# The turned copy of a block inverse: updated by products instead of transposed at every level

### What does this kernel compute?

```python
def step(S, inp):
    r_t, w_t, k_t, v_t, kk_t, a_t = inp
    sa = jnp.einsum('bhij,bhj->bhi', S, -kk_t)
    S = (S * w_t[:, :, None, :] + sa[..., None] * (kk_t * a_t)[:, :, None, :]
         + v_t[..., None] * k_t[:, :, None, :])
    return S, jnp.einsum('bhij,bhj->bhi', S, r_t)
```

### What does the change do?

The turned inverse `Tm` is kept as a matrix of its own. Its first value comes from VectorE (`level_one`): for the first head of the pair from the plain products as they stand, for the second head from a second set of them, which TensorE writes to the other half of the partitions. At each level but the last, TensorE computes `Zt^T Tm` (`blocks(0, Zt, Tm, False)`) and VectorE subtracts it from `Tm`. The transposes and ScalarE's copies of them are gone; ScalarE's parts for the next pair follow one another without the copies between. The second head's crossed products now go to the other half of the partitions.

```diff
 # ScalarE
-            def inverse_turned(m, l):
-                act.wait_ge(s_Tt, NLEV * m + l + 1)
-                mark(A(Tm.rearrange("p (h b) t -> p h b t", h=2),
-                       bk[:, 2:4, 256:512].rearrange("p h (b t) -> p h b t", b=TT), ACT.Identity), s_Tme)
...
-                for l in range(NLEV):
-                    inverse_turned(m, l)
-                    if more:
-                        for part in (("r",), (), ("k", "wa"), ("wa2",), ("kk",))[l]:
-                            prep(m + 1, part)
+                if more:
+                    for part in ("r", "k", "wa", "kk"):
+                        prep(m + 1, part)
...
 # TensorE
             def plain_products(m):
...
-                        last = mm(bk[cp * C:(cp + 1) * C, h, t * C:(t + 1) * C], AR[v][r, 0, ch, :], Bt[r, ch * C:(ch + 1) * C],
-                                  start=True, stop=True)
+                        for x in range(1 + h):
+                            o_ = slice((cp ^ x) * C, (cp ^ x) * C + C)
+                            last = mm(bk[o_, h, x * 256 + t * C:x * 256 + (t + 1) * C], AR[v][r, 0, ch, :],
+                                      Bt[r, ch * C:(ch + 1) * C], start=True, stop=True)
...
-            def corners():
-
-                for q in range(BLK // 2):
-                    for j in range(2):
+            def blocks(bank, lhsT, rhs_, crossed):
+
+                for t in range(TT):
+                    for h in range(2):
                         for cp in range(2):
-                            yield q, j, cp, slice(j * C, (j + 1) * C), slice(cp * C, (cp + 1) * C), slice(q * C, (q + 1) * C)
+                            b, r = h * TT + t, slice(cp * C, (cp + 1) * C)
+                            x = cp ^ 1 if crossed and h else cp
+                            n, c0 = (bank + h, t * C) if crossed else (bank, b * C)
+                            last = mm(bk[x * C:(x + 1) * C, n, c0:c0 + C], lhsT[r, b, :], rhs_[r, b, :],
+                                      start=True, stop=True)
+                return last
 
             def level_z(m, l):
                 pe.wait_ge(s_Te, (NLEV + 1) * m + l + 1)
-                for q, j, cp, x, r, c in corners():
-                    last = mm(bk[x, cp, c], Mab[r, 2 * q + j, :], Tt[r, 2 * q + j, :], start=True, stop=True)
-                last.then_inc(s_Z, 1)
+                if l >= 1:
+                    pe.wait_ge(s_Tme, (NLEV - 1) * m + l)
+                blocks(0, Mab, Tt, True).then_inc(s_Z, 1)
+
+            def level_t(m, l):
                 if l == 0:
                     pe.wait_ge(s_AX, 2 * m + 2)
-                for q in range(BLK // 2):
-                    c0 = 256 + q % 2 * P
-                    last = tr(bk[:, 2 + q // 2, c0:c0 + P], Tt[:, 2 * q:2 * q + 2, :].rearrange("p b t -> p (b t)"), ident[:, :])
-                last.then_inc(s_Tt, 1)
-
-            def level_t(m, l):
                 pe.wait_ge(s_Ze, NLEV * m + l + 1)
-                pe.wait_ge(s_Tme, NLEV * m + l + 1)
-                for q, j, cp, x, r, c in corners():
-                    last = mm(bk[r, 2 + j, c], Tm[x, 2 * q + cp, :], Zt[x, 2 * q + cp, :], start=True, stop=True)
-                last.then_inc(s_T, 1)
+                blocks(2, Tm, Zt, True).then_inc(s_T, 1)
+                if l < NLEV - 1:
+                    blocks(0, Zt, Tm, False).then_inc(s_T, 1)
...
 # VectorE
             def level_one(m):
...
+                for h in range(2):
+                    last = V.scalar_tensor_tensor(Tm[:, h * TT:(h + 1) * TT, :],
+                                                  bk[:, h, h * 256:h * 256 + 256].rearrange("p (b t) -> p b t", b=TT), -1.0,
+                                                  lv1[:, 0, :].unsqueeze(1).to_broadcast([P, TT, C]), ALU.mult, ALU.mult)
+                    if h == 0:
+                        mark(last)
+                then(last, s_Te)
+                mark(V.tensor_tensor(Tm, Tm, idb, ALU.add))
...
             def level_t(m, l):
-                dve.wait_ge(s_T, NLEV * m + l + 1)
-                t4 = Tt.rearrange("p (q j) t -> p j q t", j=2)
+                n = (2 * NLEV - 1) * m + 2 * l
+                dve.wait_ge(s_T, n + 1)
+                t4 = Tt.rearrange("p (h b) t -> p h b t", h=2)
                 mark(V.tensor_tensor(t4, t4, by_head(2), ALU.subtract), s_Te)
+                if l < NLEV - 1:
+                    dve.wait_ge(s_T, n + 2)
+                    mark(V.tensor_tensor(Tm, Tm, bk[:, 0, :].rearrange("p (b t) -> p b t", b=BLK), ALU.subtract), s_Tme)
```

More of the change, by code:

```diff
@@ L124, in build @@
         lowm = cutA(C)
-        lv1 = cutA(C)
+        lv1 = cutA(2 * C).rearrange("p (a t) -> p a t", a=2)
         lvm = cutA(NLEV * C).rearrange("p (l t) -> p l t", l=NLEV)
@@ L302, in build @@
         s_T = sem("inverse_t_product")
-        s_Tt = sem("inverse_turned")
-        s_Tme = sem("inverse_turned_by_act")
+        s_Tme = sem("inverse_turned_stored")
         s_Te = sem("inverse_t_stored")
@@ L602, in prep @@
                     then(A(two(aT), pjs[1], ACT.Exp, scale=-1.0, bias=na0[:, m:m + 1]), s_ra)
-                if part == "wa2":
                     then(A(wa, wa, ACT.Ln, bias=1.0))
@@ L665, in deviations @@
                 mark(A(ysq, ysq, ACT.Exp, scale=-0.5), s_gna)
-            for part in ("r", "k", "wa", "wa2", "kk", "cum", "g", "v", "tv", "tb"):
+            for part in ("r", "k", "wa", "kk", "cum", "g", "v", "tv", "tb"):
                 prep(0, part)
@@ L1040, in turn_a @@
             def turn_a(m):
-                pe.wait_ge(s_Me, 4 * m + 4)
+                pe.wait_ge(s_Me, 5 * m + 4)
                 for t in range(TT):
@@ L1216, in turn_factors @@
                 pe.wait_ge(s_pp, 3 * PAIRS)
-                pe.wait_ge(s_Me, 4 * (PAIRS - 1) + 2)
+                pe.wait_ge(s_Me, 5 * (PAIRS - 1) + 2)
                 for q in range(6):
@@ L1854, in level_one @@
                 idb = id64.unsqueeze(1).to_broadcast([P, BLK, C])
-                then(V.scalar_tensor_tensor(Tt, MM[:, :, Q_AB, :], -1.0, lv1.unsqueeze(1).to_broadcast([P, BLK, C]),
+                then(V.scalar_tensor_tensor(Tt, MM[:, :, Q_AB, :], -1.0, lv1[:, 1, :].unsqueeze(1).to_broadcast([P, BLK, C]),
                                             ALU.mult, ALU.mult))
@@ L1860, in level_one @@
                                      bk[:, 0:2, 0:256].rearrange("p h (b t) -> p h b t", b=TT),
-                                     lowm.unsqueeze(1).unsqueeze(1).to_broadcast([P, 2, TT, C]), ALU.mult), s_Te)
+                                     lowm.unsqueeze(1).unsqueeze(1).to_broadcast([P, 2, TT, C]), ALU.mult), s_Me)
+                for h in range(2):
[6 more added lines that the diff above has]
+                mark(V.tensor_tensor(Tm, Tm, idb, ALU.add))
             def by_head(n):
@@ L1868, in level_z @@
                 mask = lvm[:, l, :].unsqueeze(1).unsqueeze(1).to_broadcast([P, 2, TT, C])
-                then(V.tensor_tensor(Zt.rearrange("p (q c) t -> p c q t", c=2), by_head(0), mask, ALU.mult), s_Ze)
+                then(V.tensor_tensor(Zt.rearrange("p (h b) t -> p h b t", h=2), by_head(0), mask, ALU.mult), s_Ze)
             def level_t(m, l):
-                dve.wait_ge(s_T, NLEV * m + l + 1)
-                t4 = Tt.rearrange("p (q j) t -> p j q t", j=2)
+                n = (2 * NLEV - 1) * m + 2 * l
+                dve.wait_ge(s_T, n + 1)
+                t4 = Tt.rearrange("p (h b) t -> p h b t", h=2)
                 mark(V.tensor_tensor(t4, t4, by_head(2), ALU.subtract), s_Te)
+                if l < NLEV - 1:
+                    dve.wait_ge(s_T, n + 2)
+                    mark(V.tensor_tensor(Tm, Tm, bk[:, 0, :].rearrange("p (b t) -> p b t", b=BLK), ALU.subtract), s_Tme)
             def inverse_products(m):
@@ L2265, in host_layout @@
     off = lambda a, b, m: (a // (2 * m) == b // (2 * m)) & (a % (2 * m) >= m) & (b % (2 * m) < m)
-    r["lv1"] = off(t, s, 1).astype(f)
+    r["lv1"] = np.stack([off(s, t, 1), off(t, s, 1)], 1).astype(f)
     r["lvm"] = np.stack([off(t, s, m) for m in LEVELS], 1).astype(f)
```

### What does the profiler show before the change?

One profiled execution on the slowest core, in us unless ns is written; L12 is line 12 of the kernel. 1 busy time (PEld: TensorE's weight loads), 2 busy tenths in 40 slices (PEclk: granted clock), 3 DMA queues, 4 the chain that ended last, 5 costly groups with the idle time before them and its releaser, 6 DMA issues.

```text
span 1136.0 us, 23888 instructions
## 1 busy us (share of the span) xinstructions
PE 1027.9 (90%) x10611; PEld 721.2 (63%) x10611; DVE 477.5 (42%) x887; ACT 326.0 (29%) x610; POOL 89.7 (8%) x136
## 2 busy tenths in 40 slices
PE   2698999999999999999998977999896899999993
PEld 0466777777776767777553435887663666665582
DVE  0694344453535454544556294101102444443104
ACT  2114222323233323223212222123222444443011
POOL 0002001110101010011101110000010001000010
PEclk8799999999999999999998968999998899999997
DMA  9502022120404030220506283210252023333001
GB/s 355 223 1 74 2 78 77 52 102 3 153 2 153 2 128 27 78 77 2 231 13 249 79 369 148 84 56 35 92 166 76 1 95 141 139 105 139 0 1 75
DMA packets 18391, 110.33 MB, mean 97 GB/s; under 512 B 7144, under 2 KB 9840, under 8 KB 12272
## 3 DMA queue, kind: packets, MB, share of 16 engines
q1 hardware_dynamic: 11024, 84.59, 19.9%
q0 software_dynamic: 2304, 20.97, 5.0%
q10 hardware_dynamic: 4960, 3.24, 1.0%
HBM read 102.27 MB, written 5.19 MB: 95 GB/s over the span
## 4 chain that ended last, share of the span: by engine, by line
PE 77%; DVE 9%; issue 3%; ACT 3%; ACTq 0%; DVEq 0%
PE pj L970 19%; PE pj L1454 7%; PE pj L1210 3%; PE pj L1503 3%; PE pj L1357 3%; PE pj L1361 2%; PE pj L1370 2%; PE bk L1080 2%; PE bk L1555 2%; PE bk L1086 2%; PE bk L1483 2%; PE bk L1093 2%; PE bk L903 2%; PE bk L1539 2%; PE bk L1540 2%
## 5 line engine op out<-in xcount | busy, mean ns | idle before, releaser
L970 PE MATMUL pj<-XM,ring 128*128 128x260 f32 x1024 | 258.7, 394 | 0.9 <-DVE XM L1790 0.9
L970 PEld LDWEIGHTS pj<-XM,ring 128*128 128x128 f32 x1024 | 183.7, 190 | 38.7 <-issue 12.1
L1454 PE MATMUL pj<-XM,ring 128*128 128x260 f32 x352 | 80.4, 392 | 0.0
L1454 PEld LDWEIGHTS pj<-XM,ring 128*128 128x128 f32 x352 | 68.7, 196 | 11.0
L1874 DVE TENSOR_TENSOR arena<-arena,bk 128x512 f32<-128x512 f32 x40 | 27.5, 688 | 76.3 <-PE bk L1093 76.3
L903 PE MATMUL bk<-ring,cT 128*9 128x512 f32 x256 | 37.0, 679 | 20.1 <-DMA ring<-in_ada 20.1
L639 ACT ACTIVATE ring<-bk 128x512 f32<-128x512 f32 x40 | 23.9, 597 | 106.7 <-PE bk L1086 106.4
L1869 DVE TENSOR_TENSOR arena<-bk,arena 128x512 f32<-128x512 f32 x40 | 27.7, 692 | 43.0 <-PE bk L1080 43.0
L845 ACT ACTIVATE arena<-bk,arena 128x128 f32<-128x128 f32 (+3 forms) x32 | 16.9, 528 | 82.5 <-DVE arena L2107 61.2
L1847 DVE TENSOR_TENSOR ring<-bk,arena 128x512 f32<-128x512 f32 x32 | 22.1, 689 | 38.7 <-PE bk L1035 38.1
L1210 PE MATMUL pj<-R,ring 128*128 128x512 f32 x64 | 34.1, 647 | 4.2 <-DVE R L1926 4.2
(11 more groups left out here) (344 smaller groups left out, 1768.6 us busy)
## 6 DMA issues: line engine op xcount, KB each, us to landing
ring<-in_ada SPq DMA_DIRECT2D x16, 2048.0 KB, 8.6
ring<-in_w_in SPq DMA_DIRECT2D x8, 2048.0 KB, 7.4
ring<-in_b_w_in SPq DMA_DIRECT2D x3, 2048.0 KB, 12.1
R<-in_xT SPq DMA_DIRECT2D x2, 2080.0 KB, 13.7
ring<-in_w_out SPq DMA_DIRECT2D x2, 2048.0 KB, 8.1
out_y<-R SPq DMA_DIRECT2D x4, 520.0 KB, 2.6
XM<-in_Sd SPq DMA_DIRECT2D x1, 2048.0 KB, 18.6
out_wkv_s<-XM SPq DMA_DIRECT2D x1, 2048.0 KB, 8.4
```

The costliest lines, as they stand in the source:

```text
L970: last = mm(pj[:, s, a, 0:HALF], w[:, e, k, :], XM[:, e, k, a * HALF:(a + 1) * HALF], start=(k == 0), stop=(k == KT - 1))
L1454: last = mm(pj[:, t % 2, a, 0:HALF], w[:, k, e * P:(e + 1) * P], H1[:, k, a * HALF:(a + 1) * HALF], start=(k == 0), stop=(k == KT - 1))
```

### How fast was the old version?

| what | value |
| --- | --- |
| time, median of 3 runs | 1139.2 us (1137.83 to 1144.76) |
| profiled execution, its time | 1137.83 us |
| profiled execution, its span | 1136.0 us |
| TensorE matmul busy | 1027.9 us, 90% |
| VectorE busy | 477.5 us, 42% |
| ScalarE busy | 326.0 us, 29% |
| mean granted TensorE clock | 0.955 |

### What was predicted before the run?

TensorE was taken to bound the loop over eight pairs; 4.5 + 0.35 + 0.1 added less 2.0 and 0.65 shed made 2.3 us per pair, 18 us in all, so 1157 us (range 1147 to 1167).

### What happened to the run time?

Run time went up by 1.5%.

| | before | after |
| --- | --- | --- |
| median time | 1140.54 us (1137.83 to 1144.76) | 1158.27 us (1154.91 to 1162.64) |
| ratio, 95% interval | | 1.0154 (1.0107 to 1.0202) |
| time of the profiled execution | 1137.83 us | 1155.57 us |
| its span | 1136.0 us | 1153.8 us |

The kernel became 1.5% slower.

A forecast was written before the change was run, and what follows sets the result against it.

The forecast's parts named there:

- The sum under it, 2.3 us per pair and 18 us in all: Loop over the eight pairs: 4.5 + 0.35 + 0.1 - 2.0 - 0.65 = 2.3 us per pair, 18 us for eight.
- TensorE's own work decides, and VectorE's second subtraction stays hidden: Pair loop: time follows TensorE's work; VectorE's added 0.69 us subtraction ends about 2.6 us after t products begin, filler 2.8.
- The price of an update, 1.14 us each and 4.5 for four: Four added inverse updates per pair, 16 uncrossed products each, priced like the value products: 1.14 us each, 4.5 us added.
- About 0.65 us back at the LoRA products, because ScalarE's copies no longer delay their operand k: LoRA products wait 0.79 us for k; without ScalarE's five copies about 0.65 us of that should vanish per pair.
- Transposes, 2.0 us shed, with 0.1 lost at the head sums: Five transpose passes per pair, 0.39 us each, go: 2.0 us less; head sums may lose 0.1 us waiting for ScalarE.
- Plain products, 0.35 us more: Plain products per pair grow from 16 to 24, by half of 0.72 us: 0.35 us added.
- The strongest other way, updates at the crossed rate of 0.62 us and 1141 us: Uncrossed updates run at 0.62 us: 2.1 us per pair fall away, net 0.2 us, about 1141 us; not slower.

### Why the prediction of 1157 us held, and where its sum did not

The prediction was 1157 us (1147 to 1167), slower by over 1% with a chance of 0.82. Measured were 1158.27 and 1156.32 us, ratios of 1.0154 and 1.0146. Direction and range held. The sum under it, 2.3 us per pair and 18 us in all, did not. From a pair's plain products to its inverse products (its stretch) seven pairs grew by 1.51 us and the last by 2.19, 12.8 us together; in a second trace of the changed kernel it was 13.6, of which 0.8 lie in a passage at a lower granted clock. The other 1 to 5 us of the measured difference lie outside these stretches and were in no term of the sum. That the figure came out within 2 us was therefore luck: terms some 5 us too high stood in for time that lay outside them. Whether that outside part belongs to the change stays open.

**The main cause.** TensorE's order of work sets the end of the loop over the pairs, and the change gives it more work than it takes away. The four updates of the turned inverse per pair add 2.96 us of TensorE's time and the second set of plain products 0.47, against 1.92 us that the five passes of transposes gave back. With the updates left out altogether, the pair's stretch fell from 32.72 us to 29.77 and the kernel took 1130.83 us, below the 1141.21 of the kernel before. What makes an update dear is its pattern: partitions of half `cp` into half `cp`, which uses two of the four 64 x 64 quadrants of the array. With the same 16 products written crossed, over four quadrants, an update took 0.64 us instead of 1.08, the stretch 31.17 us and the kernel 1146.71 (VectorE's subtraction was left out there too; left out alone it left the stretch at 32.72 and the kernel at 1156.39). With two quadrants and two banks of PSUM, the memory that TensorE writes, it took 1.09, so the bank is not the reason.

**TensorE's own work decides, and VectorE's second subtraction stays hidden: right.** The prediction put the end of the subtraction at 2.6 us behind the start of the t products (`Tm Zt`, in front of the update) and the end of TensorE's filler, the slices of the next pair's projections, at 2.8; in the trace of after the subtraction ends at 2.36 us (387.72 to 390.08) and the next level's z products start at 2.62. With the subtraction and its wait left out the stretch stayed at 32.72 us.

**The price of an update, 1.14 us each and 4.5 for four: the step that was mis-sized.** The pattern was read rightly from the value products, and its price nearly: an update takes 1.08 us from its start to the filler's. But it was added as if nothing else moved. Followed by the filler, the t products hold the queue for 0.62 us; followed by the update, which has the same tile size, for 0.46. So an update adds 0.92 us (1.54 less 0.62), and four would add 3.7 instead of 4.5. The Trainium skill, in "TensorEngine Tiling (Array Packing)", Tiling Modes, Key Properties, says that a change of the tiling mode, not only of the tile, drains TensorE. By that rule the t products should hand over sooner to another 64 x 64 pass than to the filler's 128 x 128 one; the trace agrees, with 0.16 us between the two.

**About 0.65 us back at the LoRA products, because ScalarE's copies no longer delay their operand k: the cause was wrong.** The wait of 0.79 us did vanish. But with the copies and the updates both left out it is there again, 0.79 us to the hundredth. The copies had not delayed k: ScalarE turns to k when TensorE ends k's projection. In the changed kernel the third level's update fills that wait, so it adds only 0.19 us there. What was booked as a gain of 0.65 us is in truth a discount of 0.73 on the third update (0.92 less 0.19). In the last pair no such wait exists; all four updates cost in full, and its stretch grew by 2.19 us.

**Transposes, 2.0 us shed, with 0.1 lost at the head sums: right.** 1.92 us came back; at the level where the head sums wait for ScalarE it was 0.05 less than at the others.

**Plain products, 0.35 us more: too small.** They took 0.47, for 8 products. The term was half of 0.72 us, the busy time of a row with 28 of the 32 weight loads; all 32 at that rate would give 0.41. In the trace of after, the plain products' loads come as the update's do, two in 58 ns, and the 16 added ones make 0.47 at that rate. With the second set left out alone, the stretch fell by just that 0.47 us, and the kernel took 1151.03 us.

**The strongest other way, updates at the crossed rate of 0.62 us and 1141 us.** The crossed updates did take about that (0.64), and with them the stretches were together 0.1 us longer than before, though the kernel's median was 5.5 us above it. But the changed kernel's updates are uncrossed, so that case did not come.

### What carries over to other kernels?

Where one engine's order of work sets the end, price an added pass by the distance to the next start, with and without it, and not by its busy time: here 0.92 us where its row shows 1.02 busy, and only 0.19 where it filled a wait. Before a wait is booked as a gain, ask what starts the work that it waits for: here that was TensorE itself, not the engine that did the work. For small products on a tiled array, count how many quadrants take turns before the number of products is compared; the four transposes of 128 x 128 that turned all 16 matrices of a level held the queue for 0.39 us, while the 16 products on two quadrants added 0.92.

### What did the runs show of the hardware?

Sixteen float32 products of 64 x 64 x 64 (32 weight loads) held TensorE for 1.08 us on two quadrants, for 0.64 us on four, and for 1.09 us on two quadrants and two banks, each up to the start of a 128 x 128 pass. Between two passes, by what they added to the distance, they took 0.92 us on two quadrants and 0.48 on four. The single weight loads of the traces show the rate: two in 58 ns on two quadrants, four in 58 ns on four. From the start of the t products, of the same size, to another 64 x 64 pass it was 0.46 us, to a 128 x 128 one 0.62. The two quadrants of the update lie across from each other; the plain products go by turns to two side by side, and they too had two loads in 58 ns. The same Key Properties of "TensorEngine Tiling (Array Packing)" in the Trainium skill say that tiles operate independently and that different tiles can load weights and multiply in parallel. More tiles in turn should then go faster, and the trace agrees, with 0.48 us on four tiles against 0.92 on two.
